# First indices of a gathered expert layer from a grid of 64 sums, with the order of the work around them changed on four engines

## The chip, the core and the metric

The kernel runs on one core of a Trainium2 chip. The core has five engines with a queue of instructions each, kept in order: PE (matrix products, written to PSUM banks), DVE and ACT (vector work), POOL (here some vector work and all indirect transfers) and SP (transfers). They tell each other what is done by semaphores. The metric is the device time of one execution in microseconds (us); lower is better.

## The reference, cut to what matters

Two transformer blocks over 256 tokens of width 1024. The change lies in the second block's last layer (`peer_ffn`) and in the mixer ahead of it:

```python
q = (xt @ w_query).reshape(T, 8, 2, 128)
s = einsum('thpd,hpkd->thpk', q, subkeys)            # 128 scores per half, 8 heads
sv, si = lax.top_k(s, 16)                            # best 16 of each half
cand = sv[:, :, 0, :, None] + sv[:, :, 1, None, :]   # 16 x 16 sums
cand_id = si[:, :, 0, :, None] * 128 + si[:, :, 1, None, :]
top_s, pos = lax.top_k(cand.reshape(T, 8, 256), 16)  # the 16 picks of a head
expert = take_along_axis(cand_id, pos); gate = softmax(top_s)
act = gelu(einsum('thkd,td->thk', u_tab[expert], x)) # one row of u per pick
out = einsum('thk,thkd->td', gate * act, v_tab[expert])
```

Each of the 256 tokens picks 16 experts in each of 8 heads. A pick is a row of `u` and a row of `v` (4 KB each) from a table in HBM.

## The kernel before, in words

The tokens lie in two tiles of 128 (t = 0, 1). A **pick** in the kernel is one (tile, head, rank): 256 picks in all, and for each of them one indirect transfer of 128 rows of 8 KB (`u` and `v` side by side), 1.05 MB. For pick i the work is:

- POOL issues the gather (L2346) when the index column is there (`idx_ready`, at every 16th pick) and the place in SBUF is free. `UV_PLAN` names for each pick the place and what frees it: the first picks wait for a PE job of the mixer (`b2`, such as `wo10`, which has read the weights that lay there) or for `row_used`; from then on pick i waits until PE has multiplied the value row of an earlier pick (`v_free`). There are 18 places; 10 of them are in use for the first few dozen picks.
- DVE multiplies the `u` row with the token's row and sums it (`dot(i)`, L3387), ACT applies gelu, the gate and builds a diagonal matrix (`applied`, L1277 to L1288), and PE multiplies the diagonal with the `v` row into two banks (`values`, L2016).

Indices come from `route(r, part, head)` on DVE, 25 parts: parts 0 to 4 find the best 16 of each half, part 5 forms the 256 sums, parts 6 to 10 find the best 16 of them, 11 posts the scores to ACT (`exp_gates`, the exponential of the gates), 12 to 21 turn positions into expert numbers by comparing with 0..15, multiplying and summing, and post `idx_ready`; 22 to 24 wait for ACT's exponentials and finish the gates.

While the first picks are routed, the mixer of tile 1 is still being computed: attention (`moba_turned`, `moba_values`, `moba_out`), gated linear attention (`gla_keys`, `gla_scores`, `gla_state`, `gla_values`, `gla_out`), the gate product `gate_part` (job `ggt1`, whose result POOL scales in L2332), and then the output product `out_projected(1, n)` (jobs `wo10`, `wo11`), which needs the finished rows `y2` (`tok_ready` at 3, posted by DVE at the end of `gla_out(1)`). The order of all this is written by hand in each engine's list. A PSUM bank is handed on in the order of the list `block2_jobs`; a `D` or `A` in that list says which engine empties the bank.

PE's list ahead of the output product ends so (before):

```python
gla_values(1)
query_part(0, 1, 0)
query_part(0, 1, 1)
pe.wait_ge(tok_ready, 3)
to_features("yT", 1, y2)
warm(4, V_BANK[0] + 1)
out_projected(1, 0)
values(0, 2)
out_projected(1, 1)
values(2, 4)
```

Of the kernel before, what the change touches and what calls it, by code (L numbers as in the profile page):

```python
# [19 lines left out]
P = 128  # L20
# [279 lines left out]
def block2_jobs():  # L300
# [12 lines left out]
    jobs += some("D", "sc00", "at10", "at11", "p10") + some("A", "p11") + some("D", "p12") + some("A", "p13", "ggt1")  # L313
    jobs += some("D", "st2", "o1") + some("A", "go10", "go11", "yT10") + some("D", "yT11", "wo10", "wo11")
# [16 lines left out]
def uv_plan(n):  # L331
# [4 lines left out]
             ("wo10", (0, 1)), 2, ("wo11", (2, 3)), FIRST]  # L336
# [56 lines left out]
def two_blocks(nc, io):  # L393
    ctx = ExitStack()
    with ctx:
# [188 lines left out]
        gel = W(12448, N_STEP, 16)  # L584
        w_cur = W(12704, N_STEP, 16)
        gsum = W(12960, 2)
        idx_u = W(12964, APART).bitcast(U32)
        idx_v = W(12968, APART).bitcast(U32)
# [322 lines left out]
        def _(act):  # L911
# [349 lines left out]
            for g in (1, 3):  # L1261
                move(pT[1][:, 2 * g:2 * g + 2, :, :], f"p1{g}", lambda b: b[:, :].rearrange("p (a k n) -> p a k n", a=2, k=2))
            move(ggate[:, 1, :], "ggt1", f=ACT.Silu, scale=s_of(1))
            gla_out(1)
            move(hT[:, 0:4, P:T], "yT10", four)
# [50 lines left out]
        def _(pe):  # L1316
# [496 lines left out]
            def second_block(first):  # L1813
# [176 lines left out]
                def query(t, g):  # L1990
                    for c in range(4):
                        query_part(t, g, c)
# [245 lines left out]
        def _(pool):  # L2238
# [90 lines left out]
            for t in range(TT):  # L2329
# [33 lines left out]
        def _(dve):  # L2363
# [920 lines left out]
            query_norm(0)  # L3284
            post(row_used)
            btook(dve.tensor_copy(qp[0][0], b4(bjob("q00"))))
            btook(dve.tensor_scalar(scores[0][0], b4(bjob("sc00")), rstd[:, 4:5], None, ALU.mult))

            def route(r, part, head=None):
# [4 lines left out]
                hh = slice(hs[0], hs[-1] + 1)  # L3294
                rr = slice(rows[0], rows[-1] + 1)
# [3 lines left out]
                io16 = bc(consts[:, C_IOTA:C_IOTA + 16].unsqueeze(1), [P, 16 * nh, 16])  # L3299
# [39 lines left out]
                if part == 11:  # L3339
                    o(dve.tensor_scalar(tj[:, hh, :], ti[:, hh, :], 15, None, ALU.bitwise_and))  # L3340
                    o(dve.tensor_tensor(gates[:, r, hh, :], tv[:, hh, :], bc(tv[:, hh, 0:1], [P, nh, 16]), ALU.subtract))
                    post(e_in)
                if part == 12:
                    o(dve.tensor_scalar(ti[:, hh, :], ti[:, hh, :], 4, None, ALU.logical_shift_right))
                    o(dve.tensor_copy(tjf[:, hh, :], tj[:, hh, :]))
                if part == 13:
                    o(dve.tensor_copy(tif[:, hh, :], ti[:, hh, :]))
                if part in (14, 17):
                    pos = tif if part == 14 else tjf
                    o(dve.tensor_tensor(oh3[:, 16 * hs[0]:16 * hs[0] + 16 * nh, :], io16,  # L3350
                                        bc(pos[:, hh, :].rearrange("p a b -> p (a b)").unsqueeze(2), [P, 16 * nh, 16]),
                                        ALU.is_equal))
# [58 lines left out]

            bsync()
            routes(0, 0, 2, 0)
            gla_masked(1)
            routes(0, 2, 5, 0)
            turned_p(1, 0)
            turned_p(1, 2)
            routes(0, 5, 8, 0)
# [4 lines left out]
            gla_out(1)  # L3423
            routes(0, 3, 5, 1)
# [4 lines left out]
            dot(0)  # L3429
            routes(0, 22, PARTS, 0)  # L3430
            dot(1)
# [95 lines left out]
```

## Time and profile before

| | |
|---|---|
| three runs | 1497.17, 1498.45, 1499.22 us (median 1498.45) |
| profiled execution | span 1496.2 us from the first instruction to the last; the median run is 2.25 us above the span, which is what lies around it |
| busy | PE 1373.3, DVE 781.1, ACT 342.0, POOL 357.0 us |
| first gather issued | 839.91 us after the span's start |
| moved by the gathers' queue (q0) | 272.17 MB |

From the first gather to the end the gathers run. The profile's times are those of one execution; its span is the sum's base and the median stands 2.25 us above it.

### The profile page before, as it was taken

How to read it: one execution, taken by the hardware profiler on the slowest of the kernel's cores; microseconds unless marked ns; L12 is line 12 of the kernel's file. 1: busy time of each engine (PE TensorE's matmuls, PEld its weight loads, DVE VectorE, ACT ScalarE, POOL GpSimd, SP SyncE). 2: the span in 40 equal slices, each digit the busy share in tenths (PEclk: the TensorE clock that was granted, in tenths of full speed). 3: DMA queues.
4: the chain of work that ended last, by engine and by line, in shares of the span. 5: the costliest groups of instructions: out<-in, count | busy, mean ns of one | idle time of the engine just before them, and what ended most of it. 6: DMA issues, size and time to landing. Idle time of an engine off the chain costs nothing.

```text
span 1496.2 us, 17190 instructions
## 1 busy us (share of the span) xinstructions
PE 1373.3 (92%) x6322; PEld 717.4 (48%) x6322; DVE 781.1 (52%) x1820; ACT 342.0 (23%) x970; POOL 357.0 (24%) x321
## 2 busy tenths in 40 slices
PE   6999999999999999999999999997987777877887
PEld 4886765444444444443566665543543333323332
DVE  2257664332332332233525788757576766667545
ACT  1435312000000000001334434322322231322123
POOL 0005403000000000000000345554554445454450
PEclk9999999999999999999999999999999999999999
DMA  9743789999999999999343699999999999999997
GB/s 382 302 148 131 287 332 347 423 427 426 425 424 426 422 426 427 424 425 427 140 169 113 249 421 421 421 420 421 421 421 421 421 422 421 422 421 422 420 422 301
DMA packets 65444, 551.36 MB, mean 369 GB/s; under 512 B 9264, under 2 KB 9536, under 8 KB 11856
## 3 DMA queue, kind: packets, MB, share of 16 engines
q1 hardware_dynamic: 26944, 278.06, 45.2%
q0 software_dynamic: 38416, 272.17, 44.0%
q8 instruction: 53, 0.87, 0.2%
q14 instruction: 31, 0.25, 0.0%
HBM read 549.16 MB, written 1.05 MB: 368 GB/s over the span
## 4 chain that ended last, share of the span: by engine, by line
PE 65%; DMA 27%; DVE 3%; ACT 2%; POOL 1%; issue 1%; DVEq 0%; POOLq 0%; SPq 0%; ACTq 0%
DMA ring<-peer_uv_d,work 18%; PE ps L2116 14%; PE ps L2016 10%; PE ps L2166 7%; PE ps L1357 6%; DMA work<-peer_uv_d,work 5%; PE ps L1844 4%; PE ps L1351 4%; PE ps L1805 4%; PE ps L2126 3%; DMA work<-expert_w_d 2%; PE ps L1673 2%; PE ps L1587 1%; PE ps L1496 1%; PE ps L1365 1%
## 5 line engine op out<-in xcount | busy, mean ns | idle before, releaser
L2016 PE MATMUL ps<-ring,work 128*128 128x512 f32 x604 | 286.4, 623 | 65.9 <-ACT work L1288 65.0
L3387 DVE CUSTOM_DVE_ANT_0 ring<-ring,work 128x1024 f32<-128x1024 f32 x152 | 186.5, 1227 | 128.8 <-DMA ring<-peer_uv_d,work 128.1
L2016 PEld LDWEIGHTS ps<-ring,work 128*128 128x128 f32 x604 | 116.1, 199 | 223.7 <-issue 133.4
L2346 POOL DMA_INDIRECT ring<-peer_uv_d,work x149 | 171.6, 1152 | 199.2 <-PE ps L2016 163.5
L2116 PE MATMUL ps<-ring,work 128*64 128x512 f32 x704 | 188.6, 592 | 1.1 <-DMA work<-expert_w_d 0.6
L2016 PE MATMUL ps<-work 128*128 128x512 f32 x272 | 125.9, 609 | 17.9 <-ACT work L1288 17.9
L1277 ACT ACTIVATE work<-work 128x2 f32<-128x2 f32 (+2 forms) x92 | 18.8, 204 | 408.4 <-DVE work L3387 408.4
L2116 PEld LDWEIGHTS ps<-ring,work 128*64 128x64 f32 x704 | 61.6, 137 | 100.4 <-issue 100.4
L3387 DVE CUSTOM_DVE_ANT_0 work<-work 128x1024 f32<-128x1024 f32 x68 | 83.2, 1224 | 48.8 <-DMA work<-peer_uv_d,work 48.6
L2318 POOL DMA_DIRECT2D mod<-subkeys_d x1 | 0.5, 548 | 452.2 <-DVEq L2995 452.2
L1130 ACT ACTIVATE work<-ps 128x512 f32<-128x512 f32 x16 | 9.6, 597 | 429.2 <-PE ps L2116 429.2
L1357 PE MATMUL ps<-ring,hT 128*128 128x512 f32 (+1 forms) x256 | 105.7, 567 | 0.0
L2928 DVE TENSOR_TENSOR work<-work,ps 128x512 f32<-128x512 f32 x16 | 11.0, 687 | 175.7 <-PE ps L2116 175.7
L2346 POOL DMA_INDIRECT work<-peer_uv_d,work x68 | 80.8, 1188 | 63.0 <-PE ps L2016 55.4
L2016 PEld LDWEIGHTS ps<-work 128*128 128x128 f32 x272 | 51.1, 195 | 83.0 <-issue 55.3
L2166 PE MATMUL ps<-ring,work 128*64 128x512 f32 x352 | 85.0, 595 | 0.7 <-DVE work L2934 0.7
L1288 ACT ACTIVATE work<-consts_sb,work 128x128 f32<-128x128 f32 x256 | 84.1, 387 | 4.4 <-PE ps L2016 4.1
L1844 PEld LDWEIGHTS ps<-hT,ring 128*128 128x128 f32 x640 | 75.7, 192 | 12.9 <-issue 12.4
L1844 PE MATMUL ps<-hT,ring 128*128 128x128 f32 x640 | 76.5, 275 | 0.0
L1357 PEld LDWEIGHTS ps<-ring,hT 128*128 128x128 f32 x256 | 47.8, 190 | 51.0 <-issue 48.9
L2116 PE MATMUL ps<-work 128*64 128x512 f32 x200 | 70.4, 592 | 0.0
L2941 DVE TENSOR_TENSOR work<-ps,mod 128x512 f32<-128x512 f32 x32 | 22.1, 691 | 89.2 <-PE ps L2166 89.2
(500 smaller groups left out, 1919.4 us busy)
## 6 DMA issues: line engine op xcount, KB each, us to landing
ring<-expert_w_d SPq DMA_DIRECT2D x66, 2048.0 KB, 22.7
work<-expert_w_d SPq DMA_DIRECT2D x32, 1024.0 KB, 22.6
ring<-w_ada_d SPq DMA_DIRECT2D x12, 2048.0 KB, 9.3
ring<-w_in_d SPq DMA_DIRECT2D x11, 2048.0 KB, 20.2
consts_sb<-expert_w_d SPq DMA_DIRECT2D x10, 1024.0 KB, 17.1
mod<-expert_w_d SPq DMA_DIRECT2D x9, 1024.0 KB, 17.8
hT<-expert_w_d SPq DMA_DIRECT2D x9, 1024.0 KB, 21.6
ring<-w_out_d SPq DMA_DIRECT2D x4, 2048.0 KB, 8.9
```

The lines of the kernel that those rows point to most:

```text
L1288: act.activation(diag[:, k % 4, :], ident, ACT.Copy, scale=w_cur[:, s, k:k + 1]).then_inc(diag_ready, 1)
L1351: last = pe.matmul(b[0:n, at:at + T], wt[:, k, c0:c0 + n], hT[:, k, :], start=(k == 0), stop=(k == KC - 1))
L1357: last = pe.matmul(b[:, at:at + n], hT[:, k, t * P:(t + 1) * P], wt[:, k, c0:c0 + n], start=(k == 0), stop=(k == KC - 1))
L1673: last = pe.matmul(ps[MID.bank(f"w{t}{n}")][:, :], mixT[k][:, t * P:(t + 1) * P], slot(N_HEAD - 2 + n)[:, k, :], start=(k == 0), stop=(k = ...
L1805: last = pe.matmul(b[:, c * P:(c + 1) * P], h_tok[:, t, k * P:(k + 1) * P], pm[:, t, :], start=(t == 0), stop=(t == TT - 1))
L1844: last = pe.matmul(b[0:n, at:at + P], wt[:, k, c0:c0 + n], hT[:, k, t * P:(t + 1) * P], start=(k == 0), stop=(k == KC - 1))
L2016: last = pe.matmul(ps[V_BANK[t] + n][:, :], diag[:, i % 4, :], v_row(i)[:, n * 512:(n + 1) * 512], start=(i % (16 * PH) == 0), stop=(i == ...
L2116: last = pe.matmul(b[u * CAP:(u + 1) * CAP, :], xeT[:, k, u * CAP:(u + 1) * CAP], wt[u](k), start=(k == 0), stop=(k == KC - 1), skip_group ...
L2126: pe.matmul(b[:, :], pgT[:, t, :], y_sb[:, n * 512:(n + 1) * 512], start=True, stop=True).then_inc(f_done, 1)
L2166: last = pe.matmul(b[u * CAP:(u + 1) * CAP, :], actT[:, c, u * CAP:(u + 1) * CAP], wt[u](c)[:, n * 512:(n + 1) * 512], start=(c == 0), sto ...
L2346: pool.indirect_dma_start(out=uv_rows(i), out_offset=None, in_=io["peer_uv"], in_offset=bass.IndirectOffsetOnAxis(ap=idx[:, s, k:k + 1], a ...
L3387: dve.tensor_tensor_reduce(out=u_row(i), in0=u_row(i), in1=h_tok[:, i // (16 * PH), :], scale=1.0, scalar=0.0, op0=ALU.mult, op1=ALU.add, ...
```

## The change

It splits the way to the first index. The first query product (job `q00`) is made and scored in two halves (`q00`/`q0b`, `sc00`/`sc0b`), so that head 0's scores exist after half of it. From head 0's best 8 and 8 a grid of 64 sums gives its first eight picks (`first_eight`), and POOL starts with those; the full route of head 0 then yields only ranks 8 to 15. `query_norm(0)` moves behind `first_eight`. The four transposes `p10` to `p13` are all emptied by ACT. On ACT the first two picks are applied ahead of `gla_out(1)`. On PE `values(0, 2)` and `values(2, 4)` stand ahead of the two output halves, and four small warm-up products are left out. POOL scales the gate of tile 1 behind the third gather instead of ahead of the first. Picks 6 and 7 reuse the places of picks 0 and 1. Some buffers move.

```diff
     steps = [("q00", (13,)), ("row", (15,)), ("p13", (17,)), ("o1", (16,)), ("go11", (12,)), ("yT10", (14,)),
-             ("wo10", (0, 1)), 2, ("wo11", (2, 3)), FIRST]
+             2, ("wo10", (0, 1)), 4, ("wo11", (2, 3)), FIRST]
...
             exp_gates(gates[:, 0, 0, :], 1)
-            applied(0, 4)
-            exp_gates(gates[:, 0, 1, :], 2)
-            applied(4, FIRST)
+            act.wait_ge(b2, BLK2.done("o1"))
+            applied(0, 2)
+            gla_out(1)
+            move(hT[:, 0:4, P:T], "yT10", four)
+            applied(2, FIRST)
             root(5)
             query(0, 1)
+            exp_gates(gates[:, 0, 1, :], 2)
...
-                query(0, 0)
+                first_query(0)
                 gla_keys(1)
                 gate_part(1, 2)
-                key_scores(0, 0)
+                first_key_scores(0)
+                first_query(1)
                 gla_scores(1)
                 gate_part(2, 4)
+                first_key_scores(1)
                 moba_turned(1)
-                gate_part(4, KC)
                 gla_state(2)
+                gate_part(4, 6)
                 moba_values(1)
+                gate_part(6, KC)
                 gla_values(1)
...
-                warm(4, V_BANK[0] + 1)
+                values(0, 2)
                 out_projected(1, 0)
-                values(0, 2)
+                values(2, 4)
                 out_projected(1, 1)
-                values(2, 4)
...
+            gate_mixed(0)
             for i in range(whole):
                 s, k = i // 16, i % 16
-                if k == 0:
-                    pool.wait_ge(idx_ready, s + 1)
+                if i == 3:
+                    gate_mixed(1)
+                if i in (0, 8):
+                    pool.wait_ge(idx_ready, 1 + i // 8)
+                elif k == 0:
+                    pool.wait_ge(idx_ready, s + 2)
...
+            def first_eight():
+                sync()
+                o(dve.tensor_tensor(cand8, bc(sv[:, 0, 0:8].unsqueeze(2), [P, 8, 8]), bc(sv[:, 1, 0:8].unsqueeze(1), [P, 8, 8]),
+                                    ALU.add))
...
+                o(dve.max(tv8, cand8_flat))
+                sync()
+                o(dve.max_index(ti8, tv8, cand8_flat))
...
+                o(dve.tensor_copy(idx[:, 0, 0:8], e8[:, 0, :]))
+                post(idx_ready)
+
             bsync()
             routes(0, 0, 2, 0)
+            first_eight()
+            first_query(1)
             gla_masked(1)
-            routes(0, 2, 5, 0)
...
+            query_norm(0)
+            post(row_used)
+            first_scores(1)
+            bsync()
+            routes(0, 2, 6, 0)
             gla_state(2)
-            routes(0, 8, 22, 0)
+            routes(0, 6, 7, 0)
+            routes(0, 8, 12, 0)
+            dot(0)
+            dot(1)
+            routes(0, 22, PARTS, 0)
             moba_out(1)
+            dot(2)
+            routes(0, 12, 22, 0)
+            gla_out(1)
```

Three places in the engines' queues. DVE, from the scores of head 0 on; before, the normed row (L3228) and the whole product's copy (L3286) stand ahead of the search (L3306, L3309):

```order
L3041 RECIPROCAL small<-small 128x1
L3228 SCALAR_TENSOR_TENSOR work<-x,small,mod 128x1024
L3286 COPY work<-ps 128x512
L3287 TENSOR_SCALAR work<-ps,small 128x512
L3306 MAX work<-work 128x8 x2
L3309 MAX_INDEX work<-work 128x8 x2
```

The same place of the changed kernel, where half a product is copied (L3317) and scaled (L3321), and the 64 sums (L3457) follow the search at once:

```order
L3071 RECIPROCAL small<-small 128x1
L3317 COPY work<-ps 128x256
L3321 TENSOR_SCALAR work<-ps,small 128x256
L3347 MAX work<-work 128x8 x2
L3350 MAX_INDEX work<-work 128x8 x2
L3457 TENSOR_TENSOR work<-work 128x64
L3459 CAST work<-work 128x2x8
L3461 MAX work<-work 128x8
L3463 MAX_INDEX work<-work 128x8
```

The row's norm is out of the way and the operands are half as wide.

PE, from the last products of the mixer of tile 1 on, before (L1835 turns `y2`, L1371 is the warm-up, L1357 is `wo10` and `wo11`, L2016 the value rows):

```order
L1844 MATMUL ps<-hT,ring 128x128 x16
L1835 MATMUL ps<-consts_sb,work 128x128 x8
L1371 MATMUL ps<-consts_sb 128x128 x4
L1357 MATMUL ps<-ring,hT 128x512 x8
L2016 MATMUL ps<-consts_sb,work 128x512 x2
L2016 MATMUL ps<-mod,work 128x512 x2
L1357 MATMUL ps<-ring,hT 128x512 x8
L2016 MATMUL ps<-work 128x512 x4
```

And in the changed kernel (L1843, L1365, L2038 are the same lines):

```order
L1852 MATMUL ps<-hT,ring 128x128 x16
L1843 MATMUL ps<-consts_sb,work 128x128 x8
L2038 MATMUL ps<-consts_sb,work 128x512 x2
L2038 MATMUL ps<-mod,work 128x512 x2
L1365 MATMUL ps<-ring,hT 128x512 x8
L2038 MATMUL ps<-work 128x512 x4
L1365 MATMUL ps<-ring,hT 128x512 x8
```

The value rows of picks 0 to 3 changed places with the output halves, and the four warm-up products are gone.

POOL, around the first gathers of the changed kernel (L2356 scales the gate; before, both of its instructions stand ahead of the first gather, and the two `ring` places come ahead of the second use of `consts_sb` and `mod`):

```order
L2356 TENSOR_TENSOR work<-work,nw 128x512
L2376 DMA consts_sb<-peer_uv_d,work 128x2048
L2376 DMA mod<-peer_uv_d,work 128x2048
L2376 DMA work<-peer_uv_d,work 128x2048
L2356 TENSOR_TENSOR work<-work,nw 128x512
L2376 DMA work<-peer_uv_d,work 128x2048 x3
L2376 DMA consts_sb<-peer_uv_d,work 128x2048
L2376 DMA mod<-peer_uv_d,work 128x2048
L2376 DMA ring<-peer_uv_d,work 128x2048 x2
```

The second scaling now stands between the third and the fourth gather, and picks 6 and 7 use the first two places again.

## Rows read from the trace of the kernel before

**Rows 1.** The page: span, and the gathers' dot products on DVE.
```profile
span 1496.2 us, 17190 instructions
...
L3387 DVE CUSTOM_DVE_ANT_0 ring<-ring,work 128x1024 f32<-128x1024 f32 x152 | 186.5, 1227 | 128.8 <-DMA ring<-peer_uv_d,work 128.1
```

**Rows 2.** Windows: busy us by engine, granted PE clock, transfer share, GB/s.
```profile
850.00:860.00 10.00, 10.00 (x25) 4.50 (x24) 7.49 (x19) 3.82 (x11) 3.93 (x4) 1.00 1.00 414
...
890.00:900.00 10.00, 10.00 (x48) 6.41 (x48) 9.46 (x27) 2.88 (x11) 4.31 (x4) 1.00 1.02 423
...
1100.00:1200.00 100.00, 75.91 (x164) 31.55 (x163) 68.97 (x177) 24.38 (x89) 46.65 (x41) 0.95 1.01 421
```

**Rows 3.** Timeline of POOL: gathers of picks 0 and 22 (start, us, waits).
```profile
839.91 1.02 POOL L2346 DMA_INDIRECT consts_sb<-peer_uv_d,work  x1 [4.77 <-DVEq L3373]
...
895.04 0.94 POOL L2346 DMA_INDIRECT work<-peer_uv_d,work  x1 [2.48 <-PE ps L2016]
```

**Rows 4.** Issue to landing (us) of picks 0, 2, 10 and 22, one each.
```profile
consts_sb<-peer_uv_d,work POOLq DMA_INDIRECT x1, 5.7
work<-peer_uv_d,work POOLq DMA_INDIRECT x1, 10.3
ring<-peer_uv_d,work POOLq DMA_INDIRECT x1, 7.8
work<-peer_uv_d,work POOLq DMA_INDIRECT x1, 8.5
```

**Rows 5.** Timeline of PE, 815 to 848 us.
```profile
815.73 7.38 PE L1844 MATMUL ps<-hT,ring 128*128 128x128 f32 x64
...
824.27 1.05 PE L1999 MATMUL ps<-mod,work 128*128 128x128 f32 x8
...
837.21 0.44 PE L1956 MATMUL ps<-work 128*128 128x128 f32 x2
...
845.85 1.09 PE L1835 MATMUL ps<-consts_sb,work 128*128 128x128 f32 x8 [0.63 <-DVEq L2378]
846.78 1.06 PE L1371 MATMUL ps<-consts_sb 128*128 128x128 f32 x8
```

**Rows 6.** Timeline of DVE, 821 to 846 us.
```profile
821.38 1.29 DVE L3228 SCALAR_TENSOR_TENSOR work<-x,small,mod 128x1024 f32<-128x1024 f32 x1 [0.15 <-DVE small L3041]
...
826.21 0.49 DVE L3306 MAX8 work<-work 128x8 f32<-128x128 f32 x2
...
835.95 0.17 DVE L3344 TENSOR_SCALAR work<-work 128x16 uint32<-128x16 uint32 x1
...
838.74 0.42 DVE L3359 TENSOR_REDUCE work<-work 128x16 f32<-128x256 f32 x1
...
839.40 0.17 DVE L3364 CAST work<-work 128x16 uint32<-128x16 f32 x1
839.72 0.20 DVE L3184 RECIPROCAL small<-small 128x8 f32<-128x8 f32 x1
...
841.59 0.49 DVE L3306 MAX8 work<-work 128x8 f32<-128x128 f32 x2
...
844.04 0.18 DVE L3196 RECIPROCAL small<-small 128x4 f32<-128x4 f32 x1 [0.66 <-ACT small L1213]
...
845.05 0.69 DVE L3202 TENSOR_TENSOR work<-work 128x512 f32<-128x512 f32 x1
```

**Rows 7.** Timeline of ACT: the gate's evacuation, an exponential, a table load.
```profile
833.11 0.69 ACT L1144 ACTIVATE work<-ps,small 128x512 f32<-128x512 f32 x1 [1.54 <-PE ps L1972]
...
848.46 0.22 ACT L1269 ACTIVATE work<-work 128x16 f32<-128x16 f32 x1
848.69 1.28 ACT L1277 ACT_TABLE_LOAD   x1
```

**Rows 8.** Timeline of PE late in the gathers: value rows after a gap.
```profile
1120.95 7.13 PE L2016 MATMUL ps<-ring,work 128*128 128x512 f32 x16 [2.84 <-ACT work L1288]
...
1170.67 8.83 PE L2016 MATMUL ps<-ring,work 128*128 128x512 f32 x16 [2.81 <-ACT work L1288]
```

More of the change, by code:

```diff
@@ L312, in block2_jobs @@
     jobs += some("D", "xT01", "s12", "s13", "q00") + some("A", "kst10", "kst11")
-    jobs += some("D", "sc00", "at10", "at11", "p10") + some("A", "p11") + some("D", "p12") + some("A", "p13", "ggt1")
-    jobs += some("D", "st2", "o1") + some("A", "go10", "go11", "yT10") + some("D", "yT11", "wo10", "wo11")
+    jobs += some("D", "sc00", "q0b", "at10", "at11", "sc0b") + some("A", "p10", "p11", "p12", "p13")
+    jobs += some("D", "st2", "o1") + some("A", "ggt1", "go10", "go11", "yT10") + some("D", "yT11", "wo10", "wo11")
     jobs += some("A", "q01", "sc01", "xT10") + some("D", "xT11")
@@ L583, in two_blocks @@
         dots = W(12192, N_STEP, 16)
[L584 to L588, printed above, removed]
+        gel = W(12800, N_STEP, 16)
+        w_cur = W(13056, N_STEP, 16)
+        gsum = W(15616, 2)
+        idx_u = W(12448, APART).bitcast(U32)
+        idx_v = W(12452, APART).bitcast(U32)
+        cand8 = W(10240, 8, 8)
+        tv8 = W(10304, 8)
+        ti8 = W(10312, 8).bitcast(U32)
+        pos8 = W(10320, 2, 8).bitcast(U32)
+        pos8f = W(10336, 2, 8)
+        e8 = W(10352, 2, 8)
+        oh8 = W(10752, 2, 8, 8)
         diag = W(6144, 4, P)
@@ L1260, in _ @@
             states_in(1)
-            for g in (1, 3):
+            for g in range(4):
                 move(pT[1][:, 2 * g:2 * g + 2, :, :], f"p1{g}", lambda b: b[:, :].rearrange("p (a k n) -> p a k n", a=2, k=2))
             move(ggate[:, 1, :], "ggt1", f=ACT.Silu, scale=s_of(1))
-            gla_out(1)
-            move(hT[:, 0:4, P:T], "yT10", four)
             def exp_gates(gates_of, turn):
@@ L1988, in query_part, with first_query, first_key_scores @@
                         last.then_inc(b2, 1)
-                def query(t, g):
-                    for c in range(4):
-                        query_part(t, g, c)
+                def first_query(half):
+                    if half == 0:
+                        btaken("xT00")
+                        btaken("xT01")
+                    b = bbank(("q00", "q0b")[half])
+                    for c in range(2):
+                        last = features_of(0, b, c * P, b2_tile(8), (2 * half + c) * P, P)
+                    last.then_inc(b2, 1)
+                def first_key_scores(half):
+                    b = bbank(("sc00", "sc0b")[half])
+                    btaken(("q00", "q0b")[half])
+                    pe.wait_ge(in_sub, 16)
+                    for c in range(2):
+                        last = pe.matmul(b[:, c * P:(c + 1) * P], qp[0][0][:, 2 * half + c, :], subT[:, 2 * half + c, :],
+                                         start=True, stop=True)
+                    last.then_inc(b2, 1)
                 def key_scores(t, g):
@@ L2328, in _, with gate_mixed @@
                 .then_inc(mix_scaled, 1)
-            for t in range(TT):
+            def gate_mixed(t):
                 pool.wait_ge(b2_a, BLK2.taken(f"ggt{t}"))
@@ L3283, in _, with first_query, first_scores @@
             query_scale(0)
[L3284 to L3287, printed above, removed]
+            def first_query(half):
+                b = bjob(("q00", "q0b")[half])
+                btook(dve.tensor_copy(qp[0][0][:, 2 * half:2 * half + 2, :], b4(b)[:, 0:2, :]))
+            def first_scores(half):
+                b = bjob(("sc00", "sc0b")[half])
+                btook(dve.tensor_scalar(scores[0][0][:, 2 * half:2 * half + 2, :], b4(b)[:, 0:2, :], rstd[:, 4:5], None,
+                                        ALU.mult))
+            first_query(0)
+            first_scores(0)
             def route(r, part, head=None):
@@ L3363, in route @@
                 if part == 21:
-                    o(dve.tensor_copy(idx[:, 2 * r + hs[0]:2 * r + hs[-1] + 1, :], e0[:, hh, :]))
+                    o(dve.tensor_copy(idx[:, 2 * r + hs[0]:2 * r + hs[-1] + 1, ks], e0[:, hh, ks]))
                     if r == N_ROUTE - 1:
@@ L3434, in _ @@
+            routes(0, 3, 5, 1)
+            dot(4)
+            routes(0, 5, 10, 1)
+            dot(5)
             out_added(1, 0)
-            dot(3)
-            routes(0, 7, 10, 1)
-            dot(4)
             routes(0, 10, 22, 1)
-            dot(5)
             out_added(1, 1)
```

59 lines of the change are left out of this document (36 added, 23 removed).

## The prediction

> **What bounds the kernel now.** I read the stretches first [rows 2]: the transfer share is 1.00 from 850 us to the end at 414 to 423 GB/s, and the dot products wait for landings, 128.1 of their 128.8 idle us in the largest group [rows 1]. So the end is set by a stream of 256 gathers that never pauses: 1.05 MB at 421 GB/s is 2.49 us per pick. Its start is the issue of pick 0 at 839.91, right after the index was written at 839.40 [rows 3, 6]. That reads as if every microsecond gained at the start were gained at the end.
>
> The next view says otherwise. Between 850 and 900 us PE is busy for all of each stretch [rows 2], and POOL issues pick 22 only when PE has multiplied an older value row (the wait of 2.48 us on L2016, [rows 3]). A gather issued to an idle queue lands 5.7 us later (pick 0); pick 22 takes 8.5 us [rows 4], so it waited about 8.5 - 5.7 = 2.8 us for its turn. That is all the lead which PE gives the stream there; in the issue and landing times of picks 12 to 28, 8.5 is the least. Later PE is busy 75.91 of 100 us [rows 2] and far ahead. The reader is to see two chains side by side: a stream that could end earlier by at most 2.8 us plus whatever PE gains, and PE's own chain, which starts anew at 845.85 with the transposes of `y2`, after a wait on DVE [rows 5].
>
> **The first index.** Before: the whole query product from 815.73, 7.38 long; DVE's normed row from 821.38, 1.29; the search at 826.21 [rows 5, 6]. After: half a product is done near 819.4, so DVE is what counts. At 821.38 it copies 256 columns instead, 0.42 (the 256-wide row at 838.74, [rows 6]), then PE makes two score products, half of 1.05 [rows 5], and a hand-over costs 0.1, then DVE scales 256 columns, 0.42: search at about 822.95, 3.3 earlier. Search: MAX 0.49 and an index scan that I put at 0.65, to 824.1. `first_eight` is nine dependent steps of 12 instructions. A 16-wide one takes 0.17 and a 256-wide one 0.42 [rows 6], so 64 columns are put at 0.22 and 128 at 0.28, with 0.04 between steps: 2.8 in all, to 826.9. From the end of the index write to the gather were 0.34 (839.57 to 839.91): pick 0 is issued at **827.3, 12.6 earlier**.
>
> **What the stream does with it.** Pick 1 waits for `row_used` (the normed row, now behind `first_eight`: near 829.8), pick 2 for `p13` (about 831). Ahead of pick 3 POOL now waits for the gate `ggt1`. PE's work from the score product (824.27) to the end of `moba_values` (837.21) was 12.94 [rows 5]; after, the same work starts at 821.9 and contains half the query product more, 3.7, so `ggt1`'s last part ends near 838.5. ACT empties it (0.69, [rows 7]) by 839.3, POOL scales until about 840.8, and picks 3, 4 and 5 follow from 841 to 850, the last ones as `go11` and `yT10` come. Three early picks are 7.5 us of transfer; after them the queue is empty. The 2 MB weight tile that SP loads once `ggt1` is done moves into that hole and costs nothing. What the early start bought is spent before 860 us, unless PE is earlier too.
>
> **PE's chain, which decides.** Its restart is `tok_ready` at the end of DVE's `gla_out(1)`: before at 845.05 + 0.69 = 845.74 [rows 6]. After: DVE comes to parts 22 to 24 near 838, but ACT makes the exponentials behind the gate: 838.6 + 0.69 + a table load 1.28 + 0.22 [rows 7] gives 840.9 with the hand-overs. Then parts 22 to 24 at 0.2 each, 0.6; `moba_out(1)` 1.87 (839.72 to 841.59); `dot(2)` 1.23 [rows 1]; parts 12 to 21, which took 3.62 (835.95 to 839.57, [rows 6]) and have six instructions halved from 256 to 128 columns, 0.14 each, 2.8; `gla_out(1)` 1.70 (844.04 to 845.74). Sum 8.2: `tok_ready` at **849.1, 3.4 later**. ACT's `gla_out(1)` is done by about 846.7, under DVE's work, so it hides, though `applied(0, 2)` stands ahead of it; without that cover each microsecond of it would count. PE has nothing queued before the wait that isn't done by 846.4 (838.5 plus the 8.0 from 837.21 to 845.85 less 0.63, [rows 5]), so it stands for some 2.7 us.
>
> Behind it PE has the same work in another order, less the warm-up (1.06 in its row, some 1.0 of the path, since it covered a wait for the turned `y2` which the value rows now cover, [rows 5]). PE is later by 3.4 - 1.0 = **2.4** at every value row after pick 3, and with it the issue of picks 16 to 28.
>
> **The sum.** Pick 22 is issued at 895.04 + 2.4 = 897.4 and lands 5.7 later at 903.1; before at 895.04 + 8.5 = 903.5. The stream ends 2.8 - 2.4 = 0.4 us earlier. Span 1496.2 plus 2.25 around it is 1498.45, the median; the forecast is **1498.0 us, no change**.
>
> The unknown is the landing time of a gather whose queue has just run dry. Bounds: its own transfer, 2.5 us, gives 8.5 - 2.5 - 2.4 = 3.6 earlier (1494.9); the smallest seen behind another gather, 7.8 (pick 10, [rows 4]), gives 1.7 later (1500.2). I take 5.7, since it was measured on an idle queue. In the Trainium skill, DMA: Bandwidth & Descriptors, "Anatomy of one DMA", a transfer from GpSimd costs about 2.0 us plus its bytes at 436 GB/s, 4.4 us here: by that figure the end would be 1.7 earlier, at 1496.8; the trace's 5.7 is longer and is used.
>
> **Rivals.**
> 1. *PE's clock falls in the new gap.* Late in the gathers PE stops for about 2.8 us again and again, with the granted clock at 0.95 in the mean [rows 2]. After such a gap of 2.7 to 2.9 us, 16 products took 7.13 in six cases and 8.54 to 8.83 in four, of which one each is shown [rows 8]: 1.7 us at the lower level (1.2 against 2.4 GHz). The new wait of 2.7 us is of that length and PE is the bound behind it: 0.4 - 1.7 is 1.3 later, **1499.7**. The Trainium skill, TensorE: Matmul & The Clock Gate, "HAM oscillation", warns that waits between bursts bring the clock down; the rows show it for some of these gaps and not for others. Chance 0.24.
> 2. *The start of the stream sets the end.* For it speaks the share of 1.00; against it the waits on L2016 and the 8.5. It gives 1498.45 - 12.6 = **1485.9**; a half-way case, with DVE not held by ACT's exponentials (about 3 us), 1495.2. Chance 0.09.
> 3. *Slower: `tok_ready` comes later still, because DVE stands in `dot(2)`.* Three dots now lie ahead of `gla_out(1)`, none before, and DVE keeps its order; behind it wait `gla_out(1)`, PE's transposes and all value rows. Pick 2, issued at 831, landed after 10.3 before [rows 4], so at 841.5; DVE comes to it at 843.4, 1.9 later, which speaks against. Each microsecond past that costs one; beyond 0.2% is reached when `tok_ready` is past 852.5, and with the clock of rival 1 past 850.8. Price at four later: **1502**. Chance 0.18.
> 4. *More lead than I think* (a landing below 5.7 us): 1494.9 to 1497. Chance 0.07.
>
> **How the numbers follow.** The forecast has 0.42. A change of 0.2% (3 us, 1495.5 to 1501.4) is about what a measurement of this kernel can tell from none. Faster: rival 2 and half of rival 4, 0.13. Slower: rival 3, 0.18. Same: 0.69. Range: from the lower bound of the landing, 1494.9, to 1502.6, which takes in rival 1 with the upper bound of the landing (1501.9) and half of rival 3; outside lie rival 2 and the other half, 0.18. The forecast's own range is 1496.5 to 1499.5.
>
> **What would show it.** In the changed profile: pick 0 issued near 827; a hole in the transfers between about 838 and 862, with POOL waiting for ACT ahead of pick 3; DVE waiting some 3 us for ACT's exponentials near 838 to 841; PE idle near 846 to 849 until the transposes of `y2`, then busy to about 950 at the full clock; pick 22 issued near 897 and landing within 6 us. The prediction is wrong if PE restarts before 847 or after 852, if landings near 900 us come much faster than 5.7 us after issue, or if the stream's landings there are more than 3 us from the old ones.

## The result, and the profile of the changed kernel

The changed kernel takes **1500.06 us** (median of 20 runs, 1498.18 to 1503.14), the kernel before 1498.32 (20 runs, 1496.00 to 1500.29): ratio 1.0013, 95% interval 1.0007 to 1.0019. The forecast was 1498.0 and no change. It is 1.7 us slower: less than the 0.2% (3 us) of the prediction, but told from no change by its interval. The profiled execution has a span of 1497.2 us.

POOL's timeline: pick 0, the gate's scaling, picks 3, 5, 8, 12, 14, 16 and 22 (start, duration, in brackets the wait ahead).

```profile
826.73 1.02 POOL L2376 DMA_INDIRECT consts_sb<-peer_uv_d,work  x1 [75.18 <-DVEq L2408]
...
838.68 1.26 POOL L2356 TENSOR_TENSOR work<-work,nw 128x512 f32<-128x512 f32 x1 [7.32 <-ACT work L1151]
840.09 0.97 POOL L2376 DMA_INDIRECT work<-peer_uv_d,work  x1 [0.15 <-issue]
...
849.80 0.94 POOL L2376 DMA_INDIRECT work<-peer_uv_d,work  x1 [6.45 <-PE ps L1843]
...
861.05 0.94 POOL L2376 DMA_INDIRECT ring<-peer_uv_d,work  x1 [5.76 <-PE ps L1365]
...
870.84 0.94 POOL L2376 DMA_INDIRECT ring<-peer_uv_d,work  x1 [5.13 <-PE ps L1365]
...
876.13 1.53 POOL L2376 DMA_INDIRECT work<-peer_uv_d,work  x1 [2.55 <-PE ps L2038]
...
881.84 1.55 POOL L2376 DMA_INDIRECT consts_sb<-peer_uv_d,work  x1 [2.54 <-PE ps L2038]
...
896.99 0.94 POOL L2376 DMA_INDIRECT ring<-peer_uv_d,work  x1 [2.48 <-PE ps L2038]
```

Pick 0 goes out 13.2 us earlier than in [rows 3], but each later one waits for the mixer or for PE, and pick 22 goes out at 896.99 instead of 895.04. Executions enter this part up to 2.6 us apart, before the change touches anything. So I count from the start of the first query product from here on: 815.73 before [rows 5], 814.90 here. On that clock pick 0 is 12.4 earlier (11.8 for 24.2) and pick 22 is 2.8 later (82.1 for 79.3).

DVE's timeline ahead of PE's restart.

```profile
840.23 0.17 DVE L3415 TENSOR_REDUCE work<-work 128x1 f32<-128x16 f32 x1 [2.66 <-ACT work L1274]
...
842.45 1.22 DVE L3426 CUSTOM_DVE_ANT_0 work<-work 128x1024 f32<-128x1024 f32 x1
...
847.92 0.69 DVE L3232 TENSOR_TENSOR work<-work 128x512 f32<-128x512 f32 x1 [0.47 <-DVE work L3229]
```

PE's timeline: the last query product of the mixer, the turned `y2`, the first value row.

```profile
843.63 5.47 PE L1852 MATMUL ps<-hT,ring 128*128 128x128 f32 x32 [1.73 <-ACT work L1217]
848.93 1.04 PE L1843 MATMUL ps<-consts_sb,work 128*128 128x128 f32 x8
849.80 1.88 PE L2038 MATMUL ps<-consts_sb,work 128*128 128x512 f32 x4
```

DVE waits for ACT's exponentials, as forecast, and `dot(2)` (842.45) waits for nothing. `tok_ready` comes at 848.61, 33.7 after the first query product against 30.0. PE's wait stands elsewhere than I said: 1.73 us ahead of the last query product, for a bank that ACT empties late because it makes two picks first. After it the granted clock is 0.59 in the mean (next view) and the product takes 5.47 instead of 3.84. Nearly all of both lies under the wait for `tok_ready`: PE restarts 0.32 us after it, and restarted 0.11 after it before [rows 5, 6].

Windows (columns as in [rows 2]).

```profile
844.00:848.00 4.00, 4.00 (x24) 4.00 (x23) 3.07 (x12) 1.95 (x6) 0.00 (x0) 0.59 0.96 403
852.00:860.00 8.00, 8.00 (x20) 3.56 (x19) 5.94 (x20) 2.54 (x11) 2.70 (x2) 1.00 0.97 347
860.00:868.00 8.00, 8.00 (x20) 3.59 (x19) 4.92 (x16) 1.28 (x1) 3.76 (x4) 1.00 0.77 276
880.00:888.00 8.00, 8.00 (x33) 4.61 (x32) 7.77 (x28) 3.06 (x13) 4.63 (x3) 1.00 0.98 344
888.00:900.00 12.00, 12.00 (x64) 8.17 (x64) 11.61 (x32) 2.54 (x10) 5.90 (x5) 1.00 0.98 408
900.00:950.00 50.00, 50.00 (x178) 26.97 (x177) 41.99 (x129) 21.95 (x66) 28.10 (x24) 1.00 1.01 417
```

The kernel before in two of these stretches:

```profile
860.00:868.00 8.00, 8.00 (x20) 3.48 (x19) 6.88 (x19) 3.82 (x8) 2.62 (x3) 1.00 1.01 422
...
880.00:888.00 8.00, 8.00 (x43) 5.47 (x42) 7.86 (x29) 2.80 (x13) 6.19 (x4) 1.00 1.01 419
```

Here the stream is slow. Before, it moved 422 and 419 GB/s in these two stretches, and 414 to 423 in [rows 2]. Now it runs at 276 to 347 between 852 and 868, and at 344 between 880 and 888, there with a share of 0.98: the transfer engines are busy, but each transfer is slower. From 852 on PE is busy in all of it, at the full clock.

For the runs below one more reading is needed. A gather is 128 packets of 8 KB. I count the gathers' packets in the order of their ends; pick n is **through** when 99% of (n + 1) times 128 are. At full rate a pick takes 2.49 us, so pick 24 follows pick 13 by 27.4. Issue and passage in us after the first query product, one profiled execution each:

| kernel | issue 0 | issue 14 | issue 18 | issue 22 | through 13 | through 17 | through 24 | 13 to 24 |
|---|---|---|---|---|---|---|---|---|
| before | 24.2 | 58.5 | 68.9 | 79.3 | 63.6 | 73.4 | 90.8 | 27.2 |
| changed | 11.8 | 61.2 | 71.7 | 82.1 | 63.9 | 76.2 | 93.5 | 29.6 |
| e3 | 11.8 | 58.7 | 69.1 | 79.5 | 62.3 | 73.7 | 90.9 | 28.6 |
| e4 | 24.2 | 61.0 | 71.4 | 81.8 | 66.1 | 75.8 | 93.2 | 27.1 |
| e5 | 24.2 | 63.6 | 74.1 | 84.5 | 68.5 | 78.3 | 95.7 | 27.2 |
| e6 | 11.8 | 62.4 | 72.2 | 79.1 | 65.3 | 77.2 | 94.4 | 29.1 |
| e8 | 16.0 | 63.8 | 74.2 | 84.7 | 67.2 | 77.8 | 95.8 | 28.6 |
| e9 | 11.9 | 58.7 | 68.4 | 75.3 | 61.4 | 73.5 | 90.7 | 29.3 |
| e14 | 11.8 | 58.8 | 73.2 | 83.7 | 64.0 | 73.9 | 95.0 | 31.0 |
| e16 | 11.8 | 56.4 | 72.5 | 79.4 | 61.5 | 71.4 | 92.7 | 31.2 |
| e17 | 11.8 | 56.4 | 67.6 | 74.7 | 62.3 | 72.1 | 89.3 | 27.0 |

In the changed kernel pick 13 is through when it was before (63.9 for 63.6): the 12.4 us of the start are gone by then. From there to pick 24 it loses another 2.4 us. That makes 2.7 at pick 24 in these two executions; the medians of 20 runs differ by 1.7, with an interval from 1.0 to 2.8.

### The profile page after: what moved, and what is told of

It is laid out like the page before. It is cut to its first block, busy times and chain, and to the rows that moved or that the text cites. A ratio compares the mean times of both kernels' runs of the same rounds, so it can differ in the third digit from the quotient of the medians.

```text
span 1497.2 us, 17194 instructions
## 1 busy us (share of the span) xinstructions
PE 1373.2 (92%) x6314; PEld 717.7 (48%) x6314; DVE 781.6 (52%) x1832; ACT 342.1 (23%) x972; POOL 354.9 (24%) x321
## 3 DMA queue, kind: packets, MB, share of 16 engines
q0 software_dynamic: 38416, 272.17, 44.2%
## 4 chain that ended last, share of the span: by engine, by line
PE 64%; DMA 30%; ACT 2%; DVE 2%; issue 1%; POOL 1%; SPq 0%; POOLq 0%; DVEq 0%; ACTq 0%
DMA ring<-peer_uv_d,work 17%; PE ps L2140 14%; PE ps L2038 10%; PE ps L2190 7%; DMA work<-peer_uv_d,work 7%; PE ps L1365 6%; PE ps L1852 4%; PE ps L1359 4%; PE ps L1813 4%; PE ps L2150 3%; DMA ring<-w_ada_d 2%; DMA mod<-peer_uv_d,work 2%; DMA work<-expert_w_d 2%; PE ps L1681 2%; PE ps L1595 1%
## 5 line engine op out<-in xcount | busy, mean ns | idle before, releaser
L2038 PE MATMUL ps<-ring,work 128*128 128x512 f32 x596 | 287.3, 631 | 71.1 <-ACT work L1293 70.3
L2038 PEld LDWEIGHTS ps<-ring,work 128*128 128x128 f32 x596 | 115.7, 201 | 229.6 <-issue 134.7
L2038 PE MATMUL ps<-work 128*128 128x512 f32 x280 | 130.6, 609 | 15.9 <-ACT work L1293 15.9
L1365 PE MATMUL ps<-ring,hT 128*128 128x512 f32 (+1 forms) x256 | 105.6, 567 | 0.0
L2038 PEld LDWEIGHTS ps<-work 128*128 128x128 f32 x280 | 52.5, 195 | 83.2 <-issue 57.3
L1852 PEld LDWEIGHTS ps<-hT,ring 128*128 128x128 f32 x640 | 77.4, 195 | 14.7 <-issue 12.4
L1852 PE MATMUL ps<-hT,ring 128*128 128x128 f32 x640 | 78.3, 279 | 1.8 <-ACT work L1217 1.7
L1365 PEld LDWEIGHTS ps<-ring,hT 128*128 128x128 f32 x256 | 47.9, 190 | 51.4 <-issue 49.6
```

The source lines that it names most:

```text
L1365: last = pe.matmul(b[:, at:at + n], hT[:, k, t * P:(t + 1) * P], wt[:, k, c0:c0 + n], start=(k == 0), stop=(k == KC - 1))
L1852: last = pe.matmul(b[0:n, at:at + P], wt[:, k, c0:c0 + n], hT[:, k, t * P:(t + 1) * P], start=(k == 0), stop=(k == KC - 1))
L2038: last = pe.matmul(ps[V_BANK[t] + n][:, :], diag[:, i % 4, :], v_row(i)[:, n * 512:(n + 1) * 512], start=(i % (16 * PH) == 0), stop=(i == ...
```

## The experiments

The theories as the expectations name them: **A**, the prediction's, the end follows PE's value rows, and pick 22 is where they hold the stream; **B**, the fall of PE's clock is the loss; **C**, the start of the stream or its early holes set the end; **D**, formed after the first eight runs, the stream loses its ground at picks 12 to 17. Times are medians, and ratios to the kernel before on the same chip.

**e1.** POOL scales the gate one gather later.

```diff
-                if i == 3:
+                if i == 4:
                     gate_mixed(1)
```

> Changed kernel (1500.06 us) with POOL scaling the gate of tile 1 ahead of the fifth gather instead of ahead of the fourth, so that pick 3 no longer waits for ACT. Theory A (the end follows PE's value rows, and PE's restart hangs on tok_ready): pick 3 goes out some 3 us earlier (near 837), the hole in the transfers at 836.5 to 840 closes, and nothing else moves: 1500.1, within 0.6. Theory C (the holes early in the stream are what was lost): 3 us of transfer are won, 1497.1.

1500.49 us, 1.0018 (1.0009 to 1.0027). Pick 3 is through at 26.3 instead of 32.4, pick 24 at 93.6 (93.5 in the changed kernel). The early hole costs nothing; C falls here.

**e2, e18, e19.** The gap ahead of the last query product filled with seven (e2) or eight (e19) warm-up products; e18 is the changed kernel beside e19.

```diff
                 gla_values(1)
+                warm(7, V_BANK[0] + 1)
                 query_part(0, 1, 0)
```

> Changed kernel with seven 128-wide warm-up products (about 1.8 us) in the gap of 1.73 us in which PE waits for ACT ahead of the last query product of the mixer, so that the granted clock shouldn't fall there (the product took 5.47 instead of 3.84). Theory A: PE is done earlier by up to 1.6 us, but then waits for tok_ready near 848.6 as before: 0.3 us at the most, 1499.8. Theory B (the fall of the clock is the loss): 1.6 us come back, 1498.4.

> The changed kernel itself, as the neighbour of the next run on the same chip: 1500.1, ratio to the kernel before 1.0013 as measured. In its profile the restart of PE tells the cost of the clock in that execution: 33.8 us after the first query product where the granted clock stays, up to 35.2 where it falls for long.

> The changed kernel with eight warm-up products in PE's gap ahead of the last query product (seven in the run before). If the fall of the clock is a third of a microsecond in the mean, as the five profiles with that gap suggest (0.2, 0.1, 1.4, 0 and 0 us): 0.3 us below the changed kernel, which can't be told from it. If it is most of the loss (1.4 us or more in the mean): 1498.6, ratio 1.0003 or less to the kernel before.

e2: 1498.65, 1.0007 (0.9998 to 1.0016). Side by side, e18: 1500.31, 1.0012 (1.0003 to 1.0021), e19: 1499.95, 1.0012 (1.0003 to 1.0021). PE's timeline in e18:

```profile
844.36 5.47 PE L1852 MATMUL ps<-hT,ring 128*128 128x128 f32 x32 [1.72 <-ACT work L1217]
849.67 1.04 PE L1843 MATMUL ps<-consts_sb,work 128*128 128x128 f32 x8
```

And in e19:

```profile
844.27 3.75 PE L1852 MATMUL ps<-hT,ring 128*128 128x128 f32 x32
849.27 1.09 PE L1843 MATMUL ps<-consts_sb,work 128*128 128x128 f32 x8 [1.25 <-DVEq L2409]
```

The first query product starts at 815.63 in e18 and at 815.44 in e19. With the clock kept, PE is done some 1.5 us sooner, but then waits 1.25 us for `tok_ready`: it restarts at 33.8 instead of 34.0, and pick 24 is through at 93.5 in e19 and at 93.4 in e18. In these executions the fall of the clock costs PE 0.2 us and the stream nothing; in that of e6 (below) the same product takes 6.66 us and PE restarts at 35.2. So the fall can cost a microsecond in some executions, but it is not the loss: the changed kernel restarts at 34.0 and pick 24 is as late as in e19. B falls, and e2's lower time did not come again. The times alone say less: the 1.0003 that B asks for is the edge of e19's interval.

**e3.** `gla_out(1)` first.

```diff
             exp_gates(gates[:, 0, 0, :], 1)
-            act.wait_ge(b2, BLK2.done("o1"))
-            applied(0, 2)
             gla_out(1)
+            applied(0, 2)
...
-            routes(0, 22, PARTS, 0)
             moba_out(1)
-            dot(2)
+            routes(0, 22, PARTS, 0)
             routes(0, 12, 22, 0)
             gla_out(1)
+            dot(2)
```

> Changed kernel with ACT making gla_out(1) ahead of the first two picks, and DVE making moba_out(1), parts 22 to 24 and 12 to 21 and then gla_out(1), with dot(2) behind it. Pick 0 stays near 827. tok_ready should come near 846.1 instead of 848.6 and PE restart some 2.6 us earlier. Theory A: the end comes earlier by the same 2 to 2.6 us, 1497.5 to 1498.1, at or a little below the kernel before. Theory C: the first gathers stand where they stood, 1500.1.

1497.45, 0.9999 (0.9990 to 1.0008). PE restarts 31.4 us after the first query product (845.50 less 814.10) instead of 34.0, and pick 24 is through 2.6 earlier. The loss is gone, with the start of the stream untouched.

**e4, e5.** The kernel before with PE alone made later, by 16 and 28 warm-up products instead of 4.

```diff
-                warm(4, V_BANK[0] + 1)
+                warm(16, V_BANK[0] + 1)
```

> Kernel before (1498.32 us) with 16 warm-up products instead of 4 ahead of the first output half of tile 1: PE alone comes 3.0 us later to every value row, at the full clock; no other engine's list is touched and the first gather stays at 839.9. It measures how much lateness of PE the stream swallows. With the 5.7 us of the prediction for a gather behind a dry queue, 2.8 us are swallowed: +0.2, 1498.5. With about 7.5 us, which the changed kernel suggests (8.5 - 2.8 + 1.8), 1.0 us is swallowed: +2.0, 1500.3. Theory C (the start of the stream sets the end): no change, 1498.3.

> The same with 28 warm-up products: PE 5.9 us later. Landing of 5.7: +3.1, 1501.4. Landing of 7.5: +4.9, 1503.2. Theory C: no change. The difference to the run with 16 should be 3.0 us under both landings (each further microsecond of PE is one of the end).

e4: 1499.62, 1.0013 (1.0004 to 1.0022); e5: 1502.03, 1.0030 (1.0018 to 1.0042). The first value row on PE, before, in e4 and in e5:

```profile
854.72 1.88 PE L2016 MATMUL ps<-consts_sb,work 128*128 128x512 f32 x4
...
857.13 1.88 PE L2016 MATMUL ps<-consts_sb,work 128*128 128x512 f32 x4
...
858.36 1.88 PE L2016 MATMUL ps<-consts_sb,work 128*128 128x512 f32 x4
```

The first query product starts at 815.73, 815.63 and 814.18, so this row comes at 39.0, 41.5 and 44.2: PE is 2.5 and 5.2 us later, not the 3.0 and 5.9 that were expected, and pick 22 goes out by as much later (table). Against 1497.94 on the same chip the medians lose 1.7 and 4.1, so the stream swallows 0.8 and 1.1; the intervals reach 1.4 and 1.8 us to either side. In the traces pick 24 is through 2.4 and 4.9 later, which leaves 0.1 and 0.3. That is the lead, measured; e4's interval and both traces shut out 2.8. The lateness is there by pick 13 already (66.1 and 68.5 for 63.6).

**e6.** The late query products three pairs of value rows later.

```diff
-                        if c < 4:
-                            query_part(t, g, c)
-                        elif c == 4:
+                        if 3 <= c < 7:
+                            query_part(t, g, c - 3)
+                        elif c == 7:
                             key_scores(t, g)
```

> Changed kernel with the four parts of each late query product three pairs of value rows later in PE's list (ACT's evacuation and the places' plan moved along), so that PE comes to the value rows of picks 12 to 14 some 5.3 us earlier, while its restart and the start of the stream stay as they are. Theory A: the transfers between 880 and 889 no longer run dry (1.7 us lost there), and the end comes 1.7 us earlier, 1498.4; what was lost ahead of 865 stays lost. Theory C (the holes ahead of 865 set the end): no change.

1499.73, 1.0013 (1.0004 to 1.0022): nothing won that the interval shows. Pick 22 goes out 3.0 us earlier than in the changed kernel, and the table shows no gain at pick 24 (PE restarted 1.2 us later in that execution, 35.2 for 34.0, by the clock, which alone doesn't take up the 1.7 that A expects). A had the wrong place: what was lost was lost by pick 17.

**e8.** Picks 0 and 1 held back.

```diff
+                if i == 0:
+                    pool.wait_ge(b2, BLK2.done("p13"))
```

> Changed kernel with picks 0 and 1 held back on POOL until PE has made p13, as pick 2 is: pick 0 is issued some 4 us later, near 831. Theory A: DVE's first dot product comes later but still ahead of ACT's exponentials (840.2), so nothing behind it moves: 1500.1, within 0.6. Theory C (the start of the stream sets the end): 1504.

1500.67, 1.0021 (1.0012 to 1.0030). Its interval overlaps that of the changed kernel. C's 1504 falls. A's time came, but its "nothing moves" was wrong: PE restarts at 36.6 instead of 34.0, and pick 24 is through 2.3 later. Why the medians show so little of that stays open. DVE's timeline shows dots 0, 1 and 2 waiting:

```profile
835.28 1.22 DVE L3428 CUSTOM_DVE_ANT_0 consts_sb<-consts_sb,work 128x1024 f32<-128x1024 f32 x1 [1.43 <-DMA consts_sb<-peer_uv_d,work]
839.02 1.23 DVE L3428 CUSTOM_DVE_ANT_0 mod<-mod,work 128x1024 f32<-128x1024 f32 x1 [2.50 <-DMA mod<-peer_uv_d,work]
843.97 1.22 DVE L3428 CUSTOM_DVE_ANT_0 work<-work 128x1024 f32<-128x1024 f32 x1 [1.50 <-DMA work<-peer_uv_d,work]
```

Behind them `gla_out(1)` is late, which is rival 3's mechanism: this order on DVE needs the early picks.

**e9.** e3 and e6 together.

> Changed kernel with both: gla_out(1) first on ACT and DVE, and the late query products three pairs later. Theory A: PE restarts 2.6 us earlier and gains 5.3 us more by pick 12, so the stream keeps what its early start gave: 2.6 + 1.7 earlier than the changed kernel, 1495.8, faster than both kernels. Theory C: 1500.1.

1496.63, 0.9994 (0.9985 to 1.0003): faster than the changed kernel, not told from the kernel before.

**e10.** PE's new order alone in the kernel before.

```diff
-                warm(4, V_BANK[0] + 1)
+                values(0, 2)
                 out_projected(1, 0)
-                values(0, 2)
-                out_projected(1, 1)
                 values(2, 4)
+                out_projected(1, 1)
```

> Kernel before (1498.32 us) with the changed order on PE alone: the value rows of picks 0 to 3 ahead of the output halves, and no warm-up products; index, DVE, ACT and POOL as before, so pick 0 still goes out at 24 us after the first query product. Theory A: the first value row needs ACT's diagonal, done near 851.7, so PE stands some 4.9 us ahead of it, and is 3.9 later (4.9 less 1.0 for the warm-up) at every row from pick 4 on; with the 0.6 to 1.3 us that the stream swallowed when PE was made 3.0 later, 2.6 to 3.3 later: 1501.3. If it is the lack of the warm-up products or the order as such that counts: 1497.3 to 1498.3.

1511.01, 1.0088 (1.0075 to 1.0101), far past what I expected. PE stands twice, and after each wait its products take up to twice their time, 3.75 for 1.88 and 6.71 for 3.60 (PE's timeline of e10):

```profile
852.07 3.75 PE L2016 MATMUL ps<-consts_sb,work 128*128 128x512 f32 x4 [5.41 <-ACT work L1288]
...
868.07 6.71 PE L2016 MATMUL ps<-work 128*128 128x512 f32 x8 [2.97 <-ACT work L1288]
```

The granted clock behind the two waits is 0.50, the lower of its two levels, 1.2 GHz (windows of e10):

```profile
852.00:856.00 4.00, 3.94 (x5) 1.85 (x6) 1.23 (x2) 0.21 (x1) 0.00 (x0) 0.50 1.00 403
...
868.00:872.00 4.00, 3.93 (x5) 1.85 (x6) 3.66 (x13) 3.09 (x5) 1.91 (x2) 0.50 0.97 367
```

The second wait comes from DVE's list, which this run leaves as it was: `dot(3)` stands behind the sum of the first output half, and that half now comes later (DVE's timeline of e10):

```profile
865.14 0.69 DVE L3217 TENSOR_TENSOR x<-x,ps 128x512 f32<-128x512 f32 x1 [11.22 <-PE ps L1357]
```

So PE's new order can't stand alone. Whether the early index or the order on DVE is what pays for it, this run doesn't separate.

**e12, e11, e13.** Rows 4 to 7 early: the rest of the query product, the turned rows and the key scores go behind row 7, with ACT's list moved along. e12 is the changed kernel with that, e13 is e3 with it, e11 is e9 with it.

```diff
-                query_part(0, 1, 2)
-                query_part(0, 1, 3)
                 values(4, FIRST)
-                key_scores(0, 1)
-                pe.wait_ge(tok_ready, 4)
-                to_features("xT", 1, x)
...
                         at += 2
+                        if at == FIRST + 2:
+                            query_part(0, 1, 2)
+                            query_part(0, 1, 3)
+                            pe.wait_ge(tok_ready, 4)
+                            to_features("xT", 1, x)
+                            key_scores(0, 1)
```

> Changed kernel (1500.06) with only that move: rows 4 and 5 3.6, rows 6 and 7 5.4 us earlier, rows from pick 8 on about where they were, so that pick 22 is issued as late as in the changed kernel; PE's restart, tok_ready and the start of the stream unchanged. Theory D: pick 24 lands at full rate behind pick 13, 2.3 us earlier: 1497.8. Theory A with pick 22 as the place where PE holds the stream: 1500.1.

> The kernel with gla_out(1) first and the late query products later (e9, 1496.63 us), and the rest of the query product of group 1, the turned rows of tile 1 and the key scores moved behind the value rows of picks 6 and 7, so that rows 4 and 5 come 3.6 and rows 6 and 7 some 5.4 us earlier. Theory D (the stream loses its ground at picks 12 to 17, which wait for rows 3 to 8, by transfers that slow down when the queue is nearly dry, and not at pick 22): pick 14's landing follows pick 12's at full rate, 2.0 us earlier than in e9: 1494.6, below both kernels. Theory A with pick 22 as the place: no change to e9, 1496.6.

> e11 without the later late query products: gla_out(1) first and rows 4 to 7 early. Theory D: the pinch at picks 12 to 17 is gone, but rows 8 to 14 now come at 5.2 us a pair and hold picks 17 to 22, which the shift would free: between 1495.5 and 1496.6, slower than e11 by 1 to 2 us. If the shift is worth nothing even then: as e11.

1505.19 (1.0055, 1.0043 to 1.0067), 1500.88 (1.0020, 1.0011 to 1.0029) and 1502.25 (1.0032, 1.0020 to 1.0044), all slower. PE's timeline of e12, the first of rows 6 and 7:

```profile
877.97 3.78 PE L2038 MATMUL ps<-consts_sb,work 128*128 128x512 f32 x4 [3.95 <-ACT work L1293]
```

Their dots stand on DVE behind the second output half. The moved work had hidden that; these runs don't test D.

**e14, e15, e16.** The same with dots 6 and 7 ahead of that half (and their gelu on ACT): on the changed kernel, on e3 and on e9.

```diff
+            dot(6)
+            dot(7)
             out_added(1, 1)
             squares(1, 5)
-            dot(6)
             query_scale(1)
             query_norm(1)
-            dot(7)
```

> Changed kernel (1500.06) with rows 6 and 7 behind rows 4 and 5 as in the run with early rows, but with dot(6) and dot(7) on DVE and their gelu on ACT ahead of the wait for the second output half, so that PE no longer stands 3.95 us for their diagonals. Rows 4, 5 come 3.6 and rows 6, 7 5.3 us earlier, rows 8 and 9 as in the changed kernel. Theory D (the stream loses at picks 14 to 17 because their gathers go out too late): picks 14 to 17 land 1 to 2 us earlier, pick 18 (issued as before) then holds the rest: between 1498.4 and 1499.5. Theory A with pick 22 as the place: 1500.1.

> The same with gla_out(1) first on ACT and DVE (e3, 1497.45 us, as the base). Theory D: 0.5 to 1.7 us below that, 1496.3. Theory A with pick 22: 1497.5.

> The same with the late query products three pairs later as well, so that rows 8 to 13 come 1.8 to 5.3 us earlier too and no gather from pick 14 on goes out as late as in the other kernels. Theory D: pick 24 lands at full rate behind pick 12 (about 88.7 us after the first query product, 90.7 with e9): 2 us below e9, 1494.7, some 0.2% below the kernel before. Theory A with pick 22: as e9, 1496.6.

1500.41 (1.0018, 1.0009 to 1.0027), 1498.18 (1.0003, 0.9994 to 1.0012) and 1498.87 (1.0004, 0.9995 to 1.0013): no gain. Windows of e14:

```profile
880.00:888.00 8.00, 6.63 (x55) 6.13 (x54) 4.62 (x16) 5.30 (x15) 0.93 (x1) 1.00 1.01 423
888.00:900.00 12.00, 12.00 (x53) 7.22 (x53) 11.68 (x35) 3.30 (x13) 4.18 (x5) 1.00 0.94 326
```

The slow stretch of the changed kernel between 880 and 888 is at 423 GB/s now, and pick 17 is through at 73.9 instead of 76.2, as D says. But pick 18 goes out at 73.2 instead of 71.7, and the next stretch pays. In e16 rows 8 and 9 wait again (PE's timeline):

```profile
884.76 5.37 PE L2037 MATMUL ps<-ring,work 128*128 128x512 f32 x8 [3.16 <-ACT work L1293]
```

**e17.** e16 with dots 8 to 11 and their gelu ahead of the query product's evacuation, and the turned rows and the next route behind dot 11.

```diff
             root(5)
+            applied(FIRST + 2, FIRST + 6)
             query(0, 1)
...
-                if i == 9:
+                if i == 11:
                     scaled_in("xT", 1, cols2)
...
-                if 10 <= i < 32:
+                if 11 <= i < 32:
```

> The last kernel (e16, 1498.87 us) with the wait of 3.16 us taken away that PE got there ahead of rows 8 and 9: DVE makes dot(8) to dot(11), and ACT their gelu and diagonals, ahead of the work on the query product, and the turned rows and the route of heads 2 and 3 come behind dot(11). Rows 4 to 7 are early as in e16, rows 8 to 13 as in e9. Theory D (each gather from pick 12 to 24 must go out early enough, and the latest of them sets the stream): pick 24 lands at full rate behind pick 12, 88.8 us after the first query product instead of 90.8: 1495.5, 0.1 to 0.2% below the kernel before. If the stream is held by something else there: as e9, 1496.6, or as e3, 1497.5.

**1495.25, 0.9986 (0.9977 to 0.9995)**: faster than the changed kernel, and by a narrow margin than the kernel before. Its windows:

```profile
880.00:888.00 8.00, 8.00 (x26) 3.93 (x25) 6.52 (x25) 2.61 (x9) 4.54 (x3) 1.00 1.01 423
888.00:900.00 12.00, 12.00 (x53) 7.37 (x52) 11.61 (x32) 5.80 (x16) 7.08 (x6) 1.00 1.02 423
900.00:950.00 50.00, 50.00 (x201) 29.04 (x200) 42.58 (x133) 18.60 (x61) 28.01 (x22) 1.00 1.01 421
```

No stretch from 880 on is slow, and picks 13 to 24 take 27.0 us. D's number came (1495.5), and the runs fit it in a wider form: each gather from pick 12 to 24 has its own latest moment, set by a value row, and the one that misses it sets the stream. Then e6 (only the later rows) and e14 (only the earlier ones) give nothing, and e17 (all of them) does. This is read from the table's columns; no run moves one gather alone, and by the intervals e17 is told from e16 and from both kernels, but not from e9.

## Why the prediction was wrong

1. **The first index**: right. Pick 0 at 826.73 (827.3 forecast); from the first query product 11.8, with 11.6 forecast.
2. **What the stream does with it**: right. Picks 3 to 5 at 840.09 to 849.80, a hole, nothing left of the start by pick 13.
3. **PE's chain**: right in kind, 0.4 short. `tok_ready` is 3.7 later, not 3.4 (DVE's wait of 0.47 ahead of its last product was not in the sum), and PE 2.8 later at pick 22's place, not 2.4; 0.1 to 0.2 of that is the clock's (e18 and e19).
4. **The sum**: the failed step. "That is all the lead which PE gives the stream there" put 2.8 us, from 8.5 less 5.7, against a PE that comes 2.4 later, and so a small gain. e4 and e5 measure a lead of 0.8 and 1.1 by the medians, and of 0.1 and 0.3 by the traces. With 0.8 to 1.1 and the 2.8 of point 3 the end comes 1.7 to 2.0 later; 1.7 was measured. Pick 22 doesn't arrive sooner either: by the packets it is through 6.4 us after its issue in the changed kernel and was 6.5 before. The sum's other bound, the 7.8 of pick 10, leaves 0.7 of lead and gives 1500.2; the choice of 5.7 over it was the error. Two readings were mixed in those 2.8 us. By the packets, pick 0 (idle queue) is through 5.1 after its issue and pick 22 before 6.5: 1.4 apart. The remaining 1.4 lie between that moment and the landing, 0.6 us in the idle queue and 2.0 in the full one. The Trainium skill, DMA: Bandwidth & Descriptors, "Why a DMA increments its semaphore by 16 and not by 1", says that up to 16 engines finish a transfer independently and the semaphore counts them all; the 2.0 us fit that, though no run here shows the engines apart. The count also can't tell whose packets ended, so in a full queue part of the 2.0 may be packets of later picks.
5. **The place**: wrong. Pick 22 had the smallest issue-to-landing of picks 12 to 28 before, but e4 and e5 show their lateness by pick 13, and in e6, e14 and e17 picks 12 to 24 all look near their limit.
6. **The unknown's other half**: I thought of a gather in a dry queue as one that lands sooner. It also transfers more slowly. Of the packets that start between 880 and 888 the changed kernel's took 371 ns in the mean against 314 before, and 32 of 336 over 500 ns against none of 409. That late gathers are the cause is argued from e14 and e17, which issue them earlier and have 423 GB/s in that stretch.
7. **Rivals.** 1 (clock): it fell, at another place, and costs nothing that the times of e18 and e19 can tell. 2 (start): refuted by the result. 3 (`dot(2)`): not in the changed kernel, real in e8. 4 (more lead): the opposite is true.

What stays open: why packets slow down there, which gather holds the stream in which run, and how e17's 2.5 us divide among its four moves.

## What to carry to other kernels

An early start of a stream is worth only what its consumer returns: look for the row that frees each of the next places, not for the first gather. Measure a lead by making the consumer later (e4, e5), since issue-to-landing holds more than waiting, and read from the trace how much later it came. When one row is made early, look at the next: the runs fit a limit that many items share, which moves the end only when all of them move.

## What the runs showed of the hardware

- A transfer share near 1.0 doesn't mean full rate: 0.98 went with 344 GB/s in the changed kernel and 1.01 with 423 in e17, over the same eight microseconds.
- PE's products took up to twice their time behind waits of 5.41 and 2.97 us (e10), 3.95 (e12: 3.78 for 1.88) and 3.16 (e16: 5.37 for 3.60), with a granted clock of 0.50 behind each. Windows of e12 and of e16:

```profile
878.00:880.00 2.00, 2.00 (x3) 0.97 (x4) 1.65 (x4) 0.20 (x1) 0.00 (x0) 0.50 1.02 430
...
885.00:888.00 3.00, 3.00 (x4) 1.27 (x5) 2.93 (x13) 1.20 (x6) 0.00 (x0) 0.50 0.89 369
```

- After 1.72 us the product took 5.47 in e18, where the granted clock fell to 0.62 in the mean between 844.4 and 848, and 3.84 in e12, in the same place, where it stayed at 1.00. The Trainium skill, TensorE: Matmul & The Clock Gate, "HAM oscillation", warns of idle gaps between bursts of products. These runs agree, and show that a wait this short sometimes costs and sometimes doesn't. PE's timeline of e12:

```profile
843.79 3.84 PE L1852 MATMUL ps<-hT,ring 128*128 128x128 f32 x32 [1.72 <-ACT work L1217]
```
